# Sample states laid out as (sample x key group) partitions, and mixer outputs and head norms computed with tokens on partitions

**Profile.** One profiled execution on the slowest core, in us unless ns is written; L12 is line 12 of the kernel. 1 busy time (PEld: TensorE's weight loads), 2 busy tenths in 40 slices (PEclk: granted clock), 3 DMA queues, 4 the chain that ended last, 5 costly groups with the idle time before them and its releaser, 6 DMA issues.

```text
span 1409.5 us, 24966 instructions
## 1 busy us (share of the span) xinstructions
PE 1362.5 (97%) x10861; PEld 1336.9 (95%) x10861; DVE 711.2 (50%) x905; ACT 482.1 (34%) x640; POOL 113.4 (8%) x77
## 2 busy tenths in 40 slices
PE   7999999999999999999999899999999999999994
PEld 6899998899989999999999899999899999999994
DVE  2657832234666565654225443346656656552255
ACT  3433231132354343443122433323543434341232
POOL 3000003100230000000002300002300000000023
PEclk9999998698989999999999899999899999999996
DMA  7222212311212222223222122222123222233201
GB/s 252 84 69 90 64 61 82 120 46 47 74 61 89 90 89 89 90 89 112 83 90 83 61 90 89 90 90 92 61 73 106 88 91 89 89 98 119 97 23 61
DMA packets 123556, 121.91 MB, mean 86 GB/s; under 512 B 2481, under 2 KB 121164, under 8 KB 123476
## 3 DMA queue, kind: packets, MB, share of 16 engines
q1 hardware_dynamic: 112916, 115.32, 25.2%
q10 hardware_dynamic: 10432, 5.24, 1.3%
q0 software_dynamic: 144, 0.39, 0.1%
HBM read 114.79 MB, written 6.55 MB: 86 GB/s over the span
## 4 chain that ended last, share of the span: by engine, by line
PE 89%; DVE 4%; ACT 2%; SPq 1%; POOL 1%; DMA 1%; issue 1%; DVEq 0%; ACTq 0%; POOLq 0%
PE ps L344 26%; PE ps L346 25%; PE ps L345 25%; PE ps L687 2%; PE ps L542 2%; PE ps L356 1%; PE ps L696 1%; POOL x_lo L859 1%; ACT x L1148 1%; PE ps L675 1%; ACT x_hi L1149 1%; DMA w_raw<-in_w_mix_in 1%; PE ps L359 1%; DVE tmp L1487 1%; DVE y_tok L1526 1%; SPq L404 1%
## 5 line engine op out<-in xcount | busy, mean ns | idle before, releaser
L344 PE MATMUL ps<-x_hi,w_hi 128*128 128x256 f32 (+1 forms) x2144 | 616.9, 288 | 0.0
L346 PE MATMUL ps<-x_hi,w_lo 128*128 128x256 f32 (+1 forms) x2144 | 611.0, 285 | 0.0
L345 PE MATMUL ps<-x_lo,w_hi 128*128 128x256 f32 (+1 forms) x2144 | 609.2, 284 | 0.0
L344 PEld LDWEIGHTS ps<-x_hi,w_hi 128*128 128x128 f32 x2144 | 409.9, 191 | 2.7 <-issue 1.2
L345 PEld LDWEIGHTS ps<-x_lo,w_hi 128*128 128x128 f32 x2144 | 411.0, 192 | 0.1
L346 PEld LDWEIGHTS ps<-x_hi,w_lo 128*128 128x128 f32 x2144 | 409.9, 191 | 0.0
L322 DVE TENSOR_TENSOR w_lo<-w_raw,w_hi 128x2048 fp32r<-128x2048 f32 (+2 forms) x103 | 234.9, 2280 | 238.1 <-ACT w_hi L317 237.8
L317 ACT ACTIVATE w_hi<-w_raw 128x2048 fp32r<-128x2048 f32 (+2 forms) x103 | 192.6, 1870 | 188.1 <-PE ps L346 174.7
L344 PE MATMUL ps<-h_hi,w_hi 128*128 128x264 f32 (+1 forms) x896 | 254.7, 284 | 0.8 <-DVE x L1491 0.8
L346 PE MATMUL ps<-h_hi,w_lo 128*128 128x264 f32 (+1 forms) x896 | 252.7, 282 | 0.0
L345 PE MATMUL ps<-h_lo,w_hi 128*128 128x264 f32 (+1 forms) x896 | 252.7, 282 | 0.0
(11 more groups left out here) (233 smaller groups left out, 1124.6 us busy)
## 6 DMA issues: line engine op xcount, KB each, us to landing
w_raw<-in_w_ffn_in SPq DMA_DIRECT2D x44, 1024.0 KB, 4.9
w_raw<-in_w_ffn_out SPq DMA_DIRECT2D x16, 1024.0 KB, 5.0
w_raw<-in_w_mix_in SPq DMA_DIRECT2D x14, 1024.0 KB, 5.1
w_raw<-in_w_sc_in SPq DMA_DIRECT2D x12, 1024.0 KB, 4.9
w_raw<-in_w_ffn_out SPq DMA_DIRECT2D x8, 768.0 KB, 4.5
w_raw<-in_w_mix_out SPq DMA_DIRECT2D x4, 1024.0 KB, 5.1
w_raw<-in_w_sc_out SPq DMA_DIRECT2D x4, 1024.0 KB, 5.2
x_tok<-in_x_prompt SPq DMA_DIRECT2D x2, 1024.0 KB, 7.6
```

The source lines that it names most:

```text
L344: e.matmul(out, wh, xh[:, k, lo:hi], start=(first and i == 0), stop=False)
L345: e.matmul(out, wh, xl[:, k, lo:hi], start=False, stop=False)
L346: mm = e.matmul(out, wl, xh[:, k, lo:hi], start=False, stop=(last and i == len(ks) - 1))
```

**Starting point.**

| | before |
|---|---|
| runs | 1411.17, 1408.47, 1399.7 us; median 1408.47 |
| profiled execution, span from first to last instruction | 1409.5 us |
| PE busy | 1362.5 us (97%) |
| DVE, ACT, POOL busy | 711.2, 482.1, 113.4 us |
| mean granted PE clock | 0.956 of full |

**Modification.**

1. GLA outputs (`gla_outputs`): the scores become the stationary operand, so tokens come out on partitions; the states of two heads are kept as one 128-row block-diagonal operand in `state_g` (POOL clears it) and the cross-chunk term is one 256-column matmul per head pair. Retention outputs are turned round the same way.
2. Samples: a partition is one of 8 samples x 16 key groups. DVE spreads q, k and decay over masks (`sample_picks`), PE folds them into per-partition coefficients (`sample_coefs`, `ret_spread`), POOL makes k times v, DVE decays, adds, multiplies by q and reduces over the keys in a partition, and one matmul per head group sums the 16 groups (`sample_out`).
3. Head norms: means and sums of squares come from ACT accumulators or DVE reductions along the free dimension; DVE scales the rows; each head is then turned to channels once (`hn_turn`), and gain, bias and gate are applied after that.
4. Retention states are loaded in the order 2, 3, 0, 1 into two buffers. One more small table (`pick`) is loaded at the start.

The diff, cut to its core and moved left (the functions it removes stand above; what is not shown is their removal, the buffers, waits and counts that go with the rest):

```diff
+o_tok = [v_g, v_r]
+o_att = [r_g[:, h, :] for h in range(GH)] + [g_r[:, h, :] for h in range(RH)]
...
+    e.dma_start(pick[:, :], c_pick).then_inc(sem("tables_loaded"), 16)
...
-        for h in range(GH):
-            p = slice((h % 2) * GDK, (h % 2 + 1) * GDK)
-            for c in range(NC):
-                t = slice(c * C, (c + 1) * C)
-                out = bank(4 + h, P, c * C, C)
-                mm = e.matmul(out, v_tok[:, c, h * DV:(h + 1) * DV], sc[:, h, t], start=True, stop=(c == 0))
-                if c:
-                    mm = e.matmul(out, state_g[p, c - 1, h // 2, :], q_t[p, h // 2, t], start=False, stop=True)
+        for c in range(NC):
+            for h in range(GH):
+                mm = e.matmul(bank(4 + c, P, h * DV, DV), sc[:, h, c * C:(c + 1) * C], v_tok[:, c, h * DV:(h + 1) * DV],
+                              start=(h == 0), stop=(c == 0), skip_group_check=True)
+            for g in range(2 if c else 0):
+                mm = e.matmul(bank(4 + c, P, g * 256, 256), q_t[:, g, c * C:(c + 1) * C], state_g[:, c - 1, g, :],
+                              start=False, stop=True, skip_group_check=True)
...
+    def sample_coefs():
         e.wait_ge(sem("rk_decayed"), 1)
+        e.wait_ge(sem("picked"), 6)
+        for x in range(3):
+            for i in range(2):
+                e.matmul(bank(4, P, x * GH * GD + i * 2 * GD, 2 * GD), pick_g[:, x, i, :], pick[:, 2 * SG:2 * SG + 8],
+                         start=True, stop=True)
+        for x in range(2):
+            for h in range(RH):
+                e.matmul(bank(4, P, 3 * GH * GD + (x * RH + h) * RD, RD), pick_r[:, x, h, :],
+                         pick[:, 2 * SG + 8 + 16 * x:2 * SG + 16 + 16 * x], start=True, stop=True)
+        for h in range(GH):
+            mm = e.matmul(bank(5, P, h * DV, DV), v_spread[:, h, :], ident[:, :], start=True, stop=True)
+        mm.then_inc(sem("coef_summed"), 1)
+    def ret_spread():
+        e.wait_ge(sem("v_r_laid"), 1)
+        e.wait_ge(sem("ret_state"), NC)
+        for h in range(RH):
+            mm = e.matmul(bank(7, P, h * DV, DV), v_spread[:, h, :], ident[:, :], start=True, stop=True)
+        mm.then_inc(sem("v_spread_summed"), 1)
+    def sample_out(grp):
+        if grp == 0:
+            e.wait_ge(sem("v_spread_copied"), 1)
+        else:
+            e.wait_ge(sem("hn_done"), 3)
+        e.wait_ge(sem("red_made"), 1 + RH * grp)
+        e.matmul(bank(4 + grp, NS), pick[:, 2 * SG + 16:2 * SG + 24], red[:, grp, :], start=True, stop=True
+                 ).then_inc(sem("samp_out"), 1)
...
-                out = bank(4 + c % 2, P, h * C, C)
-                mm = e.matmul(out, v_tok[:, c, h * DV:(h + 1) * DV], sc[:, h, t], start=True, stop=(c == 0))
+                out = bank(4 + c % 2, P, h * DV, DV)
+                mm = e.matmul(out, sc[:, h, t], v_tok[:, c, h * DV:(h + 1) * DV], start=True, stop=(c == 0))
                 if c:
-                    mm = e.matmul(out, state[:, (c - 1) % 2, h, :], q_dec[:, h, t], start=False, stop=True)
+                    mm = e.matmul(out, q_dec[:, h, t], state[:, (c - 1) % 2, h, :], start=False, stop=True)
...
+    def hn_turn(h):
+        grp = h // GH
+        e.wait_ge(sem("hn_made%d" % grp), 2)
+        if h >= GH + 2:
+            e.wait_ge(sem("hn_gained"), h - GH - 1)
+        elif h >= 2:
+            e.wait_ge(sem("hn_done"), h - 1)
+        for j in range(5):
+            n = P if j < 4 else NS
+            o = (2 + h % 2) * 1024 + 256 + j * P
+            rows = o_tok[grp][:, j, 0:T] if j < 4 else o_samp[:, grp, :]
+            tr = e.transpose(ps_t[:, o:o + n], rows[:, (h % GH) * DV:(h % GH + 1) * DV], ident[0:n, 0:n])
+        tr.then_inc(sem("hn_turned"), 1)
...
-        [gla_outputs], [ret_scores], [ret_keys], [gla_samples_turn], [lambda: ret_chunks((0, 1))],
-        [ret_samples_turn], [lambda: outer(1), lambda: sample_out(0)], [lambda: outer(3), lambda: sample_out(2)],
-        [lambda: outer(5), lambda: sample_out(4)], [lambda: hn_sums(0)], [lambda: hn_spread(2), lambda: hn_spread(3)],
-        [lambda: hn_center((GH + 2, GH + 3))]]
-    inside = [[] for _ in range(16)] + [
-        [ret_values], [lambda: ret_chunks((2, 3))], [lambda: outer(0)],
-        [lambda: outer(2), lambda: sample_out(1)], [lambda: outer(4), lambda: sample_out(3)],
-        [lambda: sample_out(5)], [lambda: hn_spread(0), lambda: hn_spread(1)], [lambda: hn_center((GH, GH + 1))]]
+        [gla_outputs], [ret_scores], [ret_keys], [sample_coefs], [lambda: ret_chunks((0, 1))],
+        [ret_spread], [lambda: sample_out(0)], [], [lambda: hn_turn(0), lambda: hn_turn(1)], [lambda: hn_turn(2), lambda: hn_turn(3)],
+        [], [lambda: sample_out(1)]]
+    inside = [[] for _ in range(16)] + [[ret_values], [lambda: ret_chunks((2, 3))]] + [[] for _ in range(6)]
...
-    hn_sums(1)
...
+    e.memset(state_g[:, :, :, :], 0.0).then_inc(sem("state_cleared"), 1)
...
+    k = coef[:, GH * GD:2 * GH * GD].rearrange("p (h d) -> p h d", h=GH)
+    e.wait_ge(sem("coef_copied"), 2)
+    e.tensor_tensor(kv_g[:, :, :, :], bc(k, 3, DV), bc(v_spread[:, :, :], 2, GD), ALU.mult).then_inc(sem("kv_g_made"), 1)
...
+    for i, h in enumerate(RET_ORDER):
+        if i >= 2:
+            e.wait_ge(sem("red_made"), i)
+        k = coef[:, 3 * GH * GD + (RH + h) * RD:3 * GH * GD + (RH + h + 1) * RD]
+        e.tensor_tensor(kv_r[:, i % 2, :, :], bc(k, 2, DV), bc(v_spread[:, h, :], 1, RD), ALU.mult
+                        ).then_inc(sem("kv_r_made"), 1)
...
+    def gla_squares():
+        e.wait_ge(sem("gla_copied"), 1)
+        e.wait_ge(sem("gla_p_stored"), 16 * GH)
+        e.activation(sq_g[:, :, :], v_g[:, :, 0:T], ACT.Square).then_inc(sem("gla_squared"), 1)
...
+    def sample_coefs():
+        e.wait_ge(sem("coef_summed"), 1)
+        e.activation(coef[:, :], bank(4, P, 0, NCOEF), ACT.Copy).then_inc(sem("coef_copied"), 1)
+        e.activation(v_spread[:, :, :], bank(5).rearrange("p (h v) -> p h v", h=GH), ACT.Copy).then_inc(sem("coef_copied"), 1)
+    def ret_lay():
+        e.wait_ge(sem("kv_g_made"), 1)
+        e.activation(v_spread[:, :, :].rearrange("p h (b g) -> p h b g", b=NS), bc(v_r[:, :, T:N], 3, SG), ACT.Copy
+                     ).then_inc(sem("v_r_laid"), 1)
+    def ret_spread():
+        e.wait_ge(sem("v_spread_summed"), 1)
+        e.activation(v_spread[:, :, :], bank(7).rearrange("p (h v) -> p h v", h=RH), ACT.Copy).then_inc(sem("v_spread_copied"), 1)
...
-            e.activation(v_r[:, :, c * C:(c + 1) * C], bank(4 + c % 2).rearrange("p (h t) -> p h t", h=RH), ACT.Copy
-                         ).then_inc(sem("ret_copied"), 1)
+            for h in range(RH):
+                ins = e.activation(v_r[:, c, h * DV:(h + 1) * DV], bank(4 + c % 2, P, h * DV, DV), ACT.Copy,
+                                   accum_out=hn_shift[:, c, h:h + 1])
+            ins.then_inc(sem("ret_copied"), 1)
...
+    def gla_states_out():
+        e.wait_ge(sem("samp_g_made"), 1)
+        for h in range(GH):
+            e.dma_start(gla_rows(gla_s, h), samp_g[:, h, :, :].rearrange("p d v -> p (d v)")).then_inc(sem("gla_s_stored"), 16)
+    def ret_states_in(hs):
+        if hs[0] == 0:
+            e.wait_ge(sem("gla_s_stored"), 16 * GH)
+            e.wait_ge(sem("red_made"), 1)
         else:
+            e.wait_ge(sem("ret_state"), NC)
         for h in hs:
+            e.dma_start(ret_state(h).rearrange("p d v -> p (d v)"), ret_rows(state_ret, h)).then_inc(sem("ret_s_loaded%d" % h), 16)
...
+    def gla_sample_copy():
+        e.wait_ge(sem("samp_out"), 1)
+        link(e.activation(o_samp[:, 0, :], bank(4, NS), ACT.Copy))
+        e.activation(red[0:NS, 0, :], o_samp[:, 0, :], ACT.Square).then_inc(sem("gla_squared"), 1)
+    def ret_sample_copy():
+        e.wait_ge(sem("samp_out"), 2)
+        for h in range(RH):
+            ins = e.activation(o_samp[:, 1, h * DV:(h + 1) * DV], bank(5, NS, h * DV, DV), ACT.Copy,
+                               accum_out=hn_shift[0:NS, NC, h:h + 1])
+        ins.then_inc(sem("ret_copied"), 1)
+    def ret_squares(c):
+        n = P if c < NC else NS
+        rows = v_r[:, c, 0:T] if c < NC else o_samp[:, 1, :]
+        junk = sq_r[:, c, :] if c < NC else red[0:NS, 1, :]
+        e.wait_ge(sem("ret_mean"), 2 if c == NC else 1)
+        for h in range(RH):
+            v = slice(h * DV, (h + 1) * DV)
+            ins = e.activation(junk[:, v], rows[:, v], ACT.Square, bias=hn_shift[0:n, c, h:h + 1],
+                               accum_out=hn_stat[0:n, 1, c, h:h + 1])
+        ins.then_inc(sem("ret_squared"), 1)
...
+        if grp:
+            e.wait_ge(sem("ret_squared"), NC + 1)
+        else:
+            e.wait_ge(sem("gla_sums"), 2)
+        e.activation(hn_stat[:, grp, :, :], hn_stat[:, grp, :, :], ACT.Sqrt, bias=eps[:, :], scale=1.0 / DV
+                     ).then_inc(sem("hn_root"), 1)
...
+    def ret_gained(h):
+        e.wait_ge(sem("hn_turned"), h + 1)
```

(73 more changed lines are left out.)

288 lines of the change are left out of this document (97 added, 191 removed).

**After the run.** The edit saved 2.9% of the run time.

| | before | changed |
|---|---|---|
| median of the runs | 1409.4 us (1399.7 to 1411.17) | 1366.55 us (1363.26 to 1368.01) |
| ratio, 95% interval | | 0.9705 [0.9681, 0.9729] |
| span of the profiled execution | 1409.5 us | 1361.4 us |
| PE busy, mean granted clock | 1362.5 us, 0.956 | 1299.1 us, 0.968 |

The changed kernel is 42.9 us faster, inside the range of 1343 to 1378 but 10.5 us above the forecast of 1356. To see where both numbers come from, the execution is cut at two marks that both kernels have: the start of `gla_outputs` on PE and the end of the last `h_lo` on DVE.

What follows compares the result with a forecast made beforehand. PE's list and its low clock among narrow operands were taken as the bound. The last h_lo moves from 341.4 to 289.0 us; less 0.4, 52 us saved: span 1357.5, median 1356, range 1343 to 1378.

Steps and rivals of the forecast that it cites:

- Both new waits: PE standing idle 5.7 us before hn_turn(0), after tile 20, and about 5.1 us inside first_unit, after tile 23.
- The tail: After tile 23: a 10.4 us chain for the retention heads' norm, of which PE would idle 5.1.
- the relay to the last `h_lo`: Heads 4 to 7 passing between engines after the tail's chain: 9.1 us, plus perhaps 1.5 for low clock.
- the wait after tile 20: PE idle before hn_turn(0) while ACT and DVE do emptying, table load, root, reciprocal, norm and sample row: 5.7 us.
- the stage: From the start of gla_outputs on PE to the last h_lo on DVE; predicted at 122.9 us.
- Each has two tiles to land: State transfers, issued on ACT as often as before, would each have two tiles' time to arrive; costed at nothing.
- unknown costs: Unpriced: ACT accumulators up to 2.9 + 1.4 us, strided reductions up to 7, POOL products slowing or blocking DVE.
- DVE or ACT becomes the bound: Rival: dearer reductions, POOL blocking DVE and accumulators make PE wait 14 to 20 us more, around 1373; chance 0.25.
- I count on full clock here: From gla_outputs to tile 23's end, 94.2 us without waits: no long one-column run remains; sample_coefs' 28 narrow records last 3 us.

Runs made afterwards that it cites:

- e1: The changed kernel with the loads of retention states 2 and 3 issued on ACT ahead of the four GLA state stores; 1365.54 us, ratio 0.9709.
- e2: The changed kernel without POOL's key-by-value products for the third and fourth retention samples; 1365.86 us, ratio 0.97.
- e3: The changed kernel with each reduction over the key dimension replaced by a copy of the first key's row; 1367.39 us, ratio 0.972.
- e9: e1 with eight accumulating squares moved behind the group-0 root on ACT; 1362.46 us, ratio 0.9689.
- e4: The changed kernel, only reordered: ACT's root after the GLA sample copy, DVE's norm ahead of the first retention sample, samples later; 1355.22 us, ratio 0.9637.
- e7: e4 with the retention heads' prompt rows normalised ahead of the sample rows and sample_out(1) moved inside first_unit; 1348.86 us, ratio 0.9589.
- e8: e7 with retention loads 2 and 3 before unit 13's w_hi, GLA stores after it, and retention samples made earlier; 1345.91 us, ratio 0.9577.
- e10: The changed kernel itself, unedited, run again beside e9; 1367.34 us, ratio 0.9723.

**Why the prediction came out as it did.**

**Right.** What bounds: PE's list and clock. The one-column records leave, the clock stays at 1.00 up to the wait but for one piece (below), and `gla_outputs` takes 5.98 us (6.1 predicted). The retention pieces, `ret_spread` and `sample_out(0)` are within 0.1 of their prices (3.48 for scores, 0.81, 0.95). Both new waits stand where they were put, released by the instructions named. The tail is near: tile 23's end to the first turn 11.3 us (10.4), the relay to the last `h_lo` 10.9 (10.6 with its low clock).

**Wrong: the size of the wait after tile 20**, 5.7 predicted and 13.1 measured, 7.4 of the stage's 12.7 us of excess. The prediction followed the chain of the root (emptying, table load, root, reciprocal, norm) and took DVE to be free when the root was done. It walked DVE's list to unit 13's `w_lo` and stopped there; `hn_inverse(0)` stands behind unit 14's, after two samples. Unit 13's was ready 2.5 us before tile 20 began, where 4.7 were predicted. At the prices of the prediction DVE would still have been there in time: from 229.7, two samples of 3.6, a sum of 0.6 and a `w_lo` of 2.2 end near 240, before the root. The load (3.7), POOL's product (1.6) and the reductions (1.4) used that up. "Each has two tiles to land" was the failing sentence for the load: the transfer was issued at 223.1, behind four stores that held ACT's queue for 3.3 us, and DVE could start on it at 233.5. The prices were in the unknown costs and in the rival *DVE or ACT becomes the bound*, but only as a case of its own; what came lies between that rival's 1373 and the forecast. e1, e2, e3 and e9 show the parts, e4 that the order decides: with the norm ahead of the samples the stage is 122.4 us. That this is near the 122.9 predicted for the change is chance, since its waits are others.

**The rest of the excess.** PE comes back from the longer wait at low clock, and the turns of heads 0 and 1 with tile 21 take 10.15 us where 8.8 were allowed, 1.3. `sample_coefs` takes 4.8 from start to start instead of 4.0: the clock falls behind its 28 narrow records, and its eight wide ones take 1.91 us in the chain, 0.24 each:

```profile
189.96 1.40 PE L634 MATMUL ps<-pick,pick_g 128*128 128x8 f32 x12
191.22 2.01 PE L638 MATMUL ps<-pick,pick_r 128*128 128x8 f32 x16
193.08 2.06 PE L641 MATMUL ps<-ident,v_spread 128*128 128x128 f32 x8
```

"I count on full clock here" failed for this one piece: 0.83 from 190 to 200 us, and the half tile behind it takes 3.6 instead of 2.9. Together they are 1.6. But the 28 records are not enough to bring the clock down: in e1, e7, e8 and e9 the same records stand in the same place, the clock stays at 1.00 and the piece takes 3.9, as predicted. The windows of e10 and e1, from the start of the piece:

```profile
192.67:202.67 10.00, 10.00 (x63) 10.00 (x62) 4.05 (x2) 3.15 (x4) 3.58 (x1) 0.66 0.00 0
...
192.00:202.00 10.00, 10.00 (x90) 10.00 (x89) 5.41 (x2) 4.35 (x7) 4.94 (x1) 1.00 0.00 0
```

What decides between them is open. The tail is 1.2 longer and the tiles and the remainder 1.2.

**Luck.** 12.7 us were lost in the stage, but the time came out only 10.5 above. The sum was built on a profile with the latest start and the slowest rest of the twelve and on a median of 1408.5, where the runs of the same kernel beside the experiments had medians of 1405.6 to 1407.4.

**What to carry to other kernels.**

When an engine's list is given a new consumer, walk that list to the very entry, adding every load, collision and reduction at its upper price, and ask what else stands ahead of it: a wait is as long as the latest of the chains that meet there. A cause that is removed alone hands its time to the next chain (e1 to e3), so first move the work that the bound engine needs soonest to the front (e4), then start early what needs no late operand (e7), then fill the idle time (e8). Measure between two marks inside the trace when the medians scatter more than the effect, and compare the granted clock ahead of the edit too: here it alone was worth up to 3.1 us between profiles that did the same work.
